# A two-layer decoder trunk: the order of TensorE's work where one stage gives way to the next

### What does this kernel compute?

```python
for layer in range(2):
    h = rmsnorm(x, g_mix[layer])
    u = h @ w_mix_in[layer]                  # 1024 x 3088
    att = dilated_attention(...)             # 4 heads, three patterns
    go = gla_mixer(...) normalised * silu(gr)
    cv = short_conv_mixer(...)
    x = x + concat(att, go, cv) @ w_mix_out[layer]
    h = rmsnorm(x, g_ffn[layer])
    if layer == 0:
        f = (silu(h @ ffn_w1) * (h @ ffn_w3)) @ ffn_w2     # hidden width 2816
    else:
        top_val, top_idx = top_k(h @ moe_router, 2)        # 2 of 8 experts
        f = sum_e gate_e * (silu(h @ w1[e]) * (h @ w3[e])) @ w2[e]   # hidden width 3584
    x = x + f
out = rmsnorm(x, g_final)
```

### What does the change do?

- At the start, nine dummies become three. After the router's logits six become three, after the count two become one.
- At the end of each mixer, row 0's turn moves from ahead of `project(3, 1)` into its middle, between the two k tiles. A new semaphore, out_half, tells DVE when the first bank of row 1 is complete, and DVE adds that half then; the second half still waits for block_used.
- In dense chunk 0, row 1's turn moves from between the groups into the middle of the second group, between its two blocks of weights.
- In the router DVE makes row 1's low part after the first pick matrices instead of ahead of the places. PE waits for the two high parts instead of the two low parts before it starts the gather; in the first half it does the high products of k = 0 to 3 first, then waits for the low parts, then goes on. The number of gather matmuls stays 64.

```diff
@@ DVE, end of mixer
                 for t in range(NT):
-                    dve.wait_ge(block_used, b + N_MIX) if t else dve.wait_ge(out_ps, l + 1)
                     for j in range(2):
+                        if t:
+                            dve.wait_ge(block_used, b + N_MIX) if j else dve.wait_ge(out_half, l + 1)
+                        elif j == 0:
+                            dve.wait_ge(out_ps, l + 1)
                         o = D * t + 512 * j
@@ DVE, route
-                for t in range(NT):
-                    o = t * D
-                    rest(xn_lo[:, o:o + D], h[:, o:o + D], xn_hi[:, o:o + D], xn_h, t + 1, xn_ready)
+                rest(xn_lo[:, 0:D], h[:, 0:D], xn_hi[:, 0:D], xn_h, 1, xn_ready)
...
                 picks(0)
+                rest(xn_lo[:, D:2 * D], h[:, D:2 * D], xn_hi[:, D:2 * D], xn_h, 2, xn_ready)
@@ PE, project and end of mixer
+                            if t and j == 3 and k == 1 and half == 0:
+                                ins.then_inc(out_half, 1)
                     if t and ks[-1] == 1:
                         ins.then_inc(block_used, 1)
-                    elif j == 3:
+                    elif j == 3 and t == 0:
                         ins.then_inc(out_ps, 1)
...
+                project(3, 1, (0,))
                 turn_rows(2 * l + 1, 0)
-                project(3, 1)
+                project(3, 1, (1,))
@@ PE, up() and dense_chunk
                 for w, nk, v in blocks:
+                    if j and between is not None:
+                        between()
                     pe.wait_ge(lo_ready, v)
...
                 if c:
                     dense_turn(c - 1, 1, turn)
+                    dense_up(c, 0, 1, turn)
                 else:
-                    turn_rows(1, 1)
-                dense_up(c, 0, 1, turn)
+                    dense_up(0, 0, 1, between=lambda: turn_rows(1, 1))
@@ PE, gather
+                def part(half, k, xn, t, start, stop):
+                    a = t * D + k * P
+                    return mm(bank[k][:, 0:4 * CAP], xn[:, a:a + P], pick[half][:, 4 * CAP * t:4 * CAP * (t + 1)],
+                              start=start, stop=stop)
...
                     pe.wait_ge(pick_sb, 4 * sweep + 2 * half + 2)
+                    if half == 0:
+                        for k in range(4):
+                            for t in range(NT):
+                                part(0, k, xn_hi, t, t == 0, False)
+                        pe.wait_ge(xn_ready, 2)
                     for k in range(KD):
...
                         for t in range(NT):
-                            a = t * D + k * P
-                            chosen_ = pick[half][:, 4 * CAP * t:4 * CAP * (t + 1)]
-                            mm(o, xn_hi[:, a:a + P], chosen_, start=t == 0, stop=False)
-                            ins = mm(o, xn_lo[:, a:a + P], chosen_, start=False, stop=t == NT - 1)
+                            if half or k >= 4:
+                                part(half, k, xn_hi, t, t == 0, False)
+                            ins = part(half, k, xn_lo, t, False, t == NT - 1)
@@ PE, dummies
-            warm_up(9)
+            warm_up(3)
...
-            keep_warm(6)
+            keep_warm(3)
...
-            keep_warm(2)
-            pe.wait_ge(xn_ready, 2)
+            keep_warm(1)
+            pe.wait_ge(xn_h, 2)
```

More of the change, by code:

```diff
@@ L278, in trunk @@
         raw_first, hi_first, lo_first = sem("raw_first"), sem("hi_first"), sem("lo_first")
-        bias_spread = sem("bias_spread")
+        bias_spread, out_half = sem("bias_spread"), sem("out_half")
         warm_set, g_ps = sem("warm_set"), sem("g_ps")
@@ L1565, in mixer, with up @@
                 project(2, 1)
+                project(3, 1, (0,))
                 turn_rows(2 * l + 1, 0)
-                project(3, 1)
-            def up(bk, f, blocks, width, waits, signal):
+                project(3, 1, (1,))
+            def up(bk, f, blocks, width, waits, signal, between=None):
                 for s, v in waits:
@@ L1609, in down, with dense_up @@
                     ins.then_inc(signal, 1)
-            def dense_up(c, t, i, turn=0):
+            def dense_up(c, t, i, turn=0, between=None):
                 n = DENSE0 + 6 * c + 2 * i
@@ L1620, in dense_up @@
                     width = HALF
-                up(2 * t + i, lambda j: rows(j, t), blocks, width, [], (h1_ps, h3_ps)[i] if t == 0 else None)
+                up(2 * t + i, lambda j: rows(j, t), blocks, width, [], (h1_ps, h3_ps)[i] if t == 0 else None, between)
             def dense_turn(c, t, turn=0):
@@ L1670, in gather @@
                             pe.wait_ge(count_sb, 1)
-                        o = bank[k][:, 0:4 * CAP]
                         for t in range(NT):
-                            a = t * D + k * P
-                            chosen_ = pick[half][:, 4 * CAP * t:4 * CAP * (t + 1)]
-                            mm(o, xn_hi[:, a:a + P], chosen_, start=t == 0, stop=False)
-                            ins = mm(o, xn_lo[:, a:a + P], chosen_, start=False, stop=t == NT - 1)
+                            if half or k >= 4:
+                                part(half, k, xn_hi, t, t == 0, False)
+                            ins = part(half, k, xn_lo, t, False, t == NT - 1)
                         ins.then_inc(xe_ps, 1)
```

### Where does the old version spend its time?

The page is one execution under the profiler, slowest core; times in us unless marked ns, Lnnn a source line. Parts: engine busy times, 40 slices in busy tenths (PEclk is TensorE's granted clock), DMA queues, the critical chain, the costliest instruction groups (busy, mean ns, idle before and its releaser), DMA issues.

```text
span 1405.4 us, 32958 instructions
## 1 busy us (share of the span) xinstructions
PE 1380.8 (98%) x14899; PEld 805.1 (57%) x14899; DVE 345.3 (25%) x425; ACT 277.9 (20%) x355; POOL 21.4 (2%) x37
## 2 busy tenths in 40 slices
PE   9999999999999999999999999999999999999995
PEld 7997788888997634533534543443453453354343
DVE  5666544446574410010010000001001001001001
ACT  4744333334642200010000000000001000000001
POOL 2000000001000000000000000000000000000000
PEclk9999999999999999999999999999999999999998
DMA  8725655415728399999999999999999999999960
GB/s 301 285 91 209 224 180 179 150 36 199 255 91 319 137 368 402 393 387 387 399 385 376 402 390 378 402 384 378 403 392 376 395 400 382 382 403 387 375 245 32
DMA packets 140260, 430.84 MB, mean 307 GB/s; under 512 B 12375, under 2 KB 18807, under 8 KB 140002
## 3 DMA queue, kind: packets, MB, share of 16 engines
q1 hardware_dynamic: 138546, 423.49, 79.5%
q0 software_dynamic: 1584, 5.33, 1.1%
HBM read 427.71 MB, written 2.11 MB: 306 GB/s over the span
## 4 chain that ended last, share of the span: by engine, by line
PE 96%; DVE 1%; ACT 1%; issue 1%; POOL 0%; DVEq 0%; POOLq 0%; ACTq 0%
PE psum L1702 41%; PE psum L1729 21%; PE psum L1244 8%; PE psum L1246 8%; PE psum L1245 8%; PE psum L1712 2%; PE psum L1460 1%; PE psum L1744 1%; DVE h L838 0%; PE psum L1263 0%; PE psum L1675 0%; PE psum L1676 0%; PE psum L1335 0%; PE psum L1316 0%; DVE x L997 0%
## 5 line engine op out<-in xcount | busy, mean ns | idle before, releaser
L1702 PE MATMUL psum<-ring,xe 128*32 128x512 f32 (+1 forms) x5952 | 568.9, 538 | 0.0
L1702 PEld LDWEIGHTS psum<-ring,xe 128*32 128x32 f32 x5952 | 189.5, 110 | 343.7 <-issue 308.6
L1729 PE MATMUL psum<-ring,gT 128*32 128x256 f32 x5376 | 296.0, 379 | 0.6 <-ACT gT L748 0.6
L1729 PEld LDWEIGHTS psum<-ring,gT 128*32 128x32 f32 x5376 | 174.6, 110 | 125.8 <-issue 13.8
L1140 DVE TENSOR_TENSOR gate<-gate,psum 128x768 f32<-128x768 f32 (+1 forms) x32 | 27.3, 854 | 601.3 <-ACT gate L743 601.3
L820 DVE TENSOR_TENSOR wlo<-raw,whi 128x2048 fp32r<-128x2048 f32 (+1 forms) x66 | 145.2, 2228 | 55.5 <-ACT whi L575 55.5
L575 ACT CAST whi<-raw 128x2048 fp32r<-128x2048 f32 (+1 forms) x66 | 120.3, 1859 | 57.1 <-PE psum L1246 32.5
L1244 PE MATMUL psum<-whi,f_hi 128*128 128x512 f32 (+1 forms) x320 | 124.2, 388 | 1.7 <-DVE wlo L820 0.9
L1246 PE MATMUL psum<-whi,f_lo 128*128 128x512 f32 (+1 forms) x320 | 122.0, 381 | 0.0
L1245 PE MATMUL psum<-wlo,f_hi 128*128 128x512 f32 (+1 forms) x320 | 122.0, 381 | 0.0
L748 ACT COPY gT<-psum 128x768 f32<-128x768 f32 (+1 forms) x32 | 23.0, 720 | 453.7 <-PE psum L1712 453.7
(11 more groups left out here) (226 smaller groups left out, 849.8 us busy)
## 6 DMA issues: line engine op xcount, KB each, us to landing
ring<-in_moe_w SPq DMA_DIRECT2D x672, 512.0 KB, 6.0
raw<-in_ffn_w SPq DMA_DIRECT2D x33, 1024.0 KB, 5.7
raw<-in_w_mix_in SPq DMA_DIRECT2D x21, 1024.0 KB, 7.3
raw<-in_w_mix_out SPq DMA_DIRECT2D x8, 1024.0 KB, 5.1
raw<-in_w_mix_in SPq DMA_DIRECT2D x4, 544.0 KB, 6.3
x<-in_x SPq DMA_DIRECT2D x2, 512.0 KB, 4.2
raw<-in_w_mix_in SPq DMA_DIRECT2D x2, 512.0 KB, 6.4
bias_by_distance<-bias_once POOLq DMA_DIRECT2D x1, 1024.0 KB, 6.4
```

The costliest lines, as they stand in the source:

```text
L1702: ins = mm(banks(j)[o:o + 32, g, 0:2 * q].rearrange("p (i c) -> p i c", i=2), rows_[:, k * CAP + 32 * g:k * CAP + 32 * (g + 1)], w[:, kk, ...
L1729: ins = mm(bank[6 + g // 2][32 * q:32 * (q + 1), 256 * (g % 2):256 * (g % 2 + 1)], gT[:, a:a + 32], w[:, o:o + 256], start=j == 0 and n == ...
```

### How long did it take before?

| | us |
|---|---|
| median of 3 runs | 1405.87 (1405.02 to 1406.98) |
| profiled execution, own time | 1407.22 |
| its span (first to last instruction) | 1405.4 |
| PE busy in the span | 1380.8 |
| DVE, ACT, POOL busy | 345.3, 277.9, 21.4 |
| mean transfer rate | 307 GB/s |

### What was expected?

PE, busy 98% of the span, was taken as the bound, so only its own time and holes count. Terms 1.2 + 5.0 + 0.7 - 0.4 = 6.5 us less than 1405.87 gave 1399.4 us; range 1396.6 to 1403.4.

### Faster or slower?

Run time stayed within half a per cent, down by 0.48%.

The changed kernel takes 1399.03 us (median of 6 runs, 1398.83 to 1400.74) against 1406.12 for the one before beside it (1405.02 to 1406.98); the ratio is 0.9952, 95% interval [0.9941, 0.9963], thus 5.2 to 8.3 us less. Forecast was 6.5 less. Put beside the kernel before a second time (experiment `b_after_again`), it took 1402.73, ratio 0.9968 [0.9957, 0.9978]: 3.1 to 6.0 us less. Both hold for the same program. The time goes with the clock: of the thirteen runs in these two sets, the seven at 1400.5 us or less have a mean granted clock of 0.992 or 0.993, the six others 0.989 to 0.991. The experiments' three sets were timed on three chips, the first comparison's chip is not on record, and whether the chip has a part is not told apart. In the profiled execution the span is 1397.2 for 1405.4 us.

The account below looks back on a forecast made before the run.

Parts of the forecast that it names:

- Layer 0 and dense chunk 0: Mixer's end in layer 0 plus row 1's turn inside the dense product: together 5.0 us less.
- The three terms: Dense chunk 0: 3.4 us idle less 0.45, 1.7 of low clock, and 0.4 from the mixer's end.
- The wait on f_lo: Layer 0, first dense product: PE waits 0.5 us for DVE's low parts, so the gain is 0.4, not 0.9.
- Start: Three dummies for nine: transposes 2.2 us earlier, but only 1.2 us gained in all.
- the discount for the clock: Start: a clock rising no earlier, or later, cuts the 2.2 us lead; 1.2 taken, 1.7 to -1.5 possible.
- Router: Fewer dummies, new order: 1.4 us gained less 1.8 for the clock, -0.4 us; ends +1.9 and -2.5.
- The gather's low clock: Router: the gather begins at half clock after fewer dummies, costing 1.8 us; bounds nothing and 3.4.
- the earlier start of the gather: Router: the count starts sooner, so the gather starts 1.9 to 0.9 us earlier, taken as 1.4.
- rival (c): Experts paced by transfers, so an earlier start only becomes waits for weights: 1405.5 us; chance 0.05.
- Rival (a): Clock stays high where the dummies were: start 1.7, router 1.9, sum 9.3 less, 1396.6 us; chance 0.13.
- Rival (b): Clock takes the most at start (0) and router (-2.5): sum 3.2 less, 1402.7 us; chance 0.15.
- Rival (d): Mid-product turn waits as long as now, DVE's order holding row 1's h: 1400.1 to 1401.8 us; chance 0.05.

Follow-up runs that it names:

- a_no_row0_inside: Changed kernel with row 0's turn back ahead of the last product of each mixer, out_half kept; 1401.67 us, ratio 0.9964 to the kernel before.
- p_router: Kernel before with the router's edits alone (three dummies for six, one for two, new order); 1408.49 us against 1406.67, ratio 1.0014.

### Why was the prediction right, point by point?

- **Layer 0 and dense chunk 0: 5.0 forecast, 5.15 measured**, and 4.3 for the dense part alone (forecast 4.3 for the case that h did not come earlier). The three terms were as worked out: the idle time (a hole of 0.21 is left for 0.45 forecast), the low-clock products behind it, the lead of row 1. The wait on f_lo came, at 0.19 us rather than 0.5 (DVE's f_lo follow the turn by 1.25, not 1.31, and the modelled end of a matmul lies some 0.16 behind its slot). What the step got wrong is the credit: turning row 0 inside gives 0.3 us, and out_half, which I called met in time and left at that, gives most of row 1's lead (7.87 of `a_no_row0_inside` for 8.54 between the additions, and 7.71 with both).
- **Layer 1: 0.7 forecast.** 7.71 for 8.54 us between the additions, 0.83; the rest of the 1.01 in the table lies in the router's products, a stage that differs between executions (16.80 to 19.83 us in fourteen traces, the clock falling at other moments).
- **Start: 1.2 forecast, 1.25 timed alone**, in an interval that reaches from 2.4 to nothing, so that the closeness is in part luck. The transposes came at 8.02 us (8.2 forecast), and the discount for the clock was called for: it rose at 9.4 to 12.0 us with nine dummies (4 traces) and at 9.7 to 14.2 with three (8 traces). Over all traces the first streamed product is at 20.20 to 21.39 us with nine dummies (4 traces, mean 21.0) and at 19.13 to 21.12 with three (8 traces, mean 20.1).
- **Router: -0.4 forecast, about -1.8 timed alone.** The sign was right and the size was off, against the 0.4 better (+0.46) of the changed kernel's first trace, which was a lucky one. Logits to experts took 18.45 to 19.70 us with six and two dummies (7 traces, mean 19.0) and 19.24 to 21.10 with three and one (6 traces, mean 20.1). The difference of the means, 1.0, has two parts. The gather's low clock, for which I took 1.8 from the stretch after 144.06, cost 1.4 to 2.3, on average 1.6: from first to last product the gather takes 12.56 to 13.51 us for 11.20 (in `b_after_again` its first sixteen products alone took 5.2 us for 2.9). That term was right. The term mis-sized is the earlier start of the gather, 1.4 forecast: it starts 6.31 to 7.33 us behind the logits (mean 7.0) where six and two dummies gave 6.98 to 8.24 (mean 7.6), thus 0.6 sooner on average. The low clock holds the count and the places as well, and the 8.24 of the kernel before, from which I worked, is the longest of the seven, because there the dummies had overrun at half rate. The rest of the 1.8 may be the clock at the last scatter, which fell in `p_router` too.
- **The experts** kept 911.23 us to the hundredth: rival (c), transfers as the bound, is dead. Rival (a) (9.3 less) was nearly met by the 8.2 of the first trace, but not by its mechanism: the gather began at the low clock, and the start was a lucky one. Rival (b), the clock taking most at both places, forecast 1402.7, and the second set measured 1402.73; its trace has the router 1.4 us worse than before (21.10 for 19.70), though the start 0.9 better (20.47 for 21.39) and not 0. Rival (d) was not seen: row 1's turn came early in every trace.
- **The end** lost 0.7 in the first trace, a term that I had not looked for although the hole of 1.9 us stands in the trace of before.

The sum came out at 6.5 for 7.1 in the first comparison and 3.8 by the medians of the second. In the first the parts off the mark partly cancelled: by its trace the start gave 1.1 and the router 0.9 more than forecast, the end took 0.7. So the placing of the two turns was understood, and that the total came within 0.6 us is in part luck. By parts alone it is 4.4 + 2.8 + 1.25 - 1.8 = 6.6. A forecast of a single number for this kernel is only as good as the clock's history, some 2 us to either side (an estimate, from the 4.0 us between the two spans of the same program).

### What carries over to other kernels?

Fill a hole with real work that is already ready: a transposition between the two halves of a product won 4.3 us, and in all ten traces that have it the long hole and the low clock behind it are gone. Dummy matmuls ahead of a dense stretch may look like waste because they overrun a wait at the low clock, but they can be what gives the stretch its full clock (here 2.9 to 5.8 us after the logits with six, 9.0 to 12.4 with three or four); take them out one place at a time and time each alone. Where a kernel's time hangs on the clock's history, profile the same kernel at least twice before a stage's number is believed.

### What did the runs show of the hardware?

- The same program had its clock fall and rise at other moments in other executions, and 4.0 us of span hung on that (1397.2 and 1401.2). The granted levels in the fourteen traces are 1.2 and 2.4 GHz and nothing between.
- The hole ahead of row 1's turn (2.78 to 3.26 us idle) saw the clock fall in or right behind it in all four traces that have it, and never in the ten with the turn inside the product (0.54 us or less). Holes of 0.77 us at the mixer's end cost no clock. The hole of 1.9 us ahead of the last scatter saw it fall in 4 of 12.
- With three and one dummies among the router's thin products, and 0.57 to 1.59 us of idle at a time, the clock was at 0.50 when the gather began, and until 3.0 to 5.1 us into it, in all six traces.
- Dummies at the low clock take twice as long: five of them took 4.10 us, where 2.2 was reckoned at the full rate.
